# The two tail normalisations of a fused decoder layer: gain products per half, the sum of squares on ScalarE, eight extra matmuls

## The chip, the cores and the metric

The kernel runs on the 8 cores of one Trainium2 chip. Each core computes the output of its own 128 rows of a sequence of 1024 and recomputes what it needs of the rows before them; there is no exchange between cores. The time is device microseconds of the slowest core. A core has five engines that run their own instruction streams and wait for each other by semaphores: TensorE (PE; its weight loads are PEld), VectorE (DVE), ScalarE (ACT), GpSimd (POOL), and SyncE (SP), which issues the DMAs here. Matmuls write PSUM; GpSimd cannot read PSUM.

## What is computed

One layer in float32. The change concerns what comes behind the attention:

```python
mix = (g_a * ret + g_b * nsa) @ w_out[i]
x = x + rms_norm(mix, norm_mix_post[i])

h = rms_norm(x, norm_ffn_pre[i])
u, v = jnp.split(h @ w_ffn_in[i], 2, axis=-1)
f = (jax.nn.silu(u) * v) @ w_ffn_out[i]
x = x + rms_norm(f, norm_ffn_post[i])

gate = jax.nn.sigmoid(rms(x) @ w_ple_gate[i])
x = x + gate * (p[i] @ w_ple[i])
```

`rms_norm(y, g)` is `y * rsqrt(mean(y*y) + 1e-6) * g`, row by row. D_MODEL is 1024, the hidden width of the FFN 2816, `p` has 256 columns.

## The kernel before

**Products in float32 from three passes.** Each operand is split into a high part and a low remainder; a product is three matmuls (`mm3`, lines 310 to 312). One weight unit is 128x1024 float32 (512 KB), two 128-row tiles by 512 columns, so six matmuls of 512 columns. For each unit SyncE loads a stage, ScalarE copies it to `w_hi` (line 291), VectorE subtracts to get `w_lo` (line 299), TensorE multiplies and then gives the pair of buffers back (`S.used`). There are four such pairs (`PAIRS = 4`), so the high part of unit u waits until unit u - 4 has been used. All engines take their instructions strictly in the order in which the program lists them, and the tail's order is written out by hand: `high(act, upto)` and `low(dve, upto)` make the splits up to a given unit at that place of the engine's stream.

**The tail.** The order on TensorE is: `out0`, `out1` (the two column halves of `mix`, in PSUM banks 4 and 5), the FFN (`u0`, `v0`, ... in chunks of 512 hidden columns, with `f00`, `f01`, ... accumulating the two halves of `f` in banks 6 and 7), `ple0` and `ple1` (the two units of `p @ w_ple`, which do not depend on the FFN), then `pg0` and `pg1` (gate, four units each).

**A normalisation (`class Norm`).** `N1` stands between `out1` and `u0`, `N2` between `f51` and `pg0`. Its chain is:

1. ScalarE squares each half out of PSUM with an accumulator (`square_y`, line 1471; each is an ACTIVATE and an ACTIVATION_READ_ACCUMULATOR) into `ss[:, 0]` and `ss[:, 1]`.
2. GpSimd adds the epsilon to the first (line 1497).
3. VectorE adds the two (line 1537).
4. GpSimd raises it to the power -0.5 (line 1499); the result is `rstd`.
5. VectorE, for three parts of the row (columns 0 to 255, 256 to 511, 512 to 1023; `PARTS`): `y = ps * rstd * gain` (line 1524), then `x = x + y` (line 1527). For `N1` the target is `x_pre`, already multiplied by the next norm's gain, and `gain` is the product of both norm vectors; `x` itself is brought up to date later (`update`, lines 1509 and 1512).
6. TensorE transposes each part, 128 columns at a time (line 1554): two, two and four transposes. The third part's four are issued ahead of the unit with tiles 2 and 3.
7. ScalarE copies the transposed part to `t_hi` (line 1487, `own_t_hi` in the trace), VectorE subtracts to get `t_lo` (line 1532, `own_t_lo`); then TensorE can take the first unit.

The division by the new row's own norm is applied later, as a scale on the products, by `rstd[:, 1]`; ScalarE's `square_x` makes its sum.

On VectorE `N1` begins behind the weight splits of `out1` (up to the third unit of `u0`) and the split of `p`; the split of `u0`'s fourth unit stands between `low(1)` and `low(2)` (`meanwhile`). For `N2` the splits up to `pg0`'s first unit are ahead, that of its second unit is in `meanwhile`. On ScalarE, `N2.scalar` (the copies of the transposed parts) stands behind the high parts of all four units of `pg0`.

Of the kernel before, what the change touches and what calls it, by code (L numbers as in the profile page):

```python
# [22 lines left out]
P = 128  # L23
# [298 lines left out]
def project_own(K, pe, name, out, x_hi, x_lo, last=NK - 1, norm=None, after={}):  # L322


    S = K.S
    for u in range(*units_of(S, name)):
        _, tiles, columns = S.U.cut[u]
        n = len(columns)
        if norm is not None:
            norm.tensor(pe, tiles)  # L330
        pe.wait_ge(S.low_made, u + 1)
        for i, k in enumerate(tiles):
            m = mm3(K.nc, out, (x_hi(k), x_lo(k)), S.pair(u, slice(i * n, (i + 1) * n)), k == 0, k == last)
        m.then_inc(S.used, 1)
        if u - units_of(S, name)[0] in after:
            after[u - units_of(S, name)[0]]()
# [1105 lines left out]
class Norm:  # L1442
# [30 lines left out]
    def square_y(self, act, half):  # L1473
        self.y_ready(act, half)
        self.squares(self.spare[:, halves[half]], self.K.ps[:, self.banks[half], :], half).then_inc(self.squared, 1)

    def turned_part(self, n):
# [27 lines left out]
    def update(self, dve, half):  # L1505
# [6 lines left out]
        nc.vector.tensor_tensor(self.x[:, cols], self.x[:, cols], self.y[:, cols], ALU.add).then_inc(self.added, 1)  # L1512

    def vector(self, dve, meanwhile):

        nc, K = self.K.nc, self.K
        x, gain = (self.x, self.post) if self.next_x is None else (self.next_x, self.next_post)

        def add(n):

            part = self.PARTS[n]
            cols, bank, at = slice(part.start * P, part.stop * P), self.banks[part.start // HB], part.start % HB * P
            y = K.ps[:, bank, at:at + (part.stop - part.start) * P]
            nc.vector.scalar_tensor_tensor(out=self.y[:, cols], in0=y, scalar=self.rstd[:, 0:1], in1=gain[:, cols],
                                           op0=ALU.mult, op1=ALU.mult).then_inc(self.scaled, 1)
            dve.wait_ge(self.scaled, self.thirds + n + 1)
            nc.vector.tensor_tensor(x[:, cols], x[:, cols], self.y[:, cols], ALU.add).then_inc(self.summed, 1)

        def low(n):
            part, turned = self.turned_part(n)  # L1530
            dve.wait_ge(self.high, self.thirds + n + 1)
            nc.vector.tensor_tensor(flat(K.t_lo[:, part, :]), turned, flat(K.t_hi[:, part, :]).bitcast(F32), ALU.subtract)\
                .then_inc(self.low, 1)

        dve.wait_ge(self.first_eps, self.nth + 1)
        dve.wait_ge(self.squared, self.thirds + 2)
        nc.vector.tensor_scalar(self.ss[:, 1:2], self.ss[:, 1:2], self.ss[:, 3:4], None, ALU.add).then_inc(self.y_mean, 1)
        dve.wait_ge(self.y_rstd, self.nth + 1)
        add(0)
        add(1)  # L1540
        low(0)
        add(2)
        low(1)
        meanwhile()
        low(2)

    def tensor(self, pe, tiles):

        src = self.x if self.next_x is None else self.next_x
        for n in {0: (0, 1), self.PARTS[0].stop: (2,)}.get(tiles[0], ()):  # L1550
            part, turned = self.turned_part(n)
            pe.wait_ge(self.summed, self.thirds + n + 1)
            for j, k in enumerate(range(part.start, part.stop)):
                m = self.K.nc.tensor.transpose(turned[:, j * P:(j + 1) * P], src[:, k * P:(k + 1) * P], self.K.ident[:])
            m.then_inc(self.turned, 1)
        pe.wait_ge(self.low, self.thirds + 1 + sum(tiles[0] >= part.stop for part in self.PARTS))


class Tail:
    OUT_BANK, H_BANK = (4, 5), (6, 3, 7)  # L1560
    U_BANK, V_BANK, A_BANK, F_BANK = (0, 1), (2, 3), (4, 5), (6, 7)
    LAST = [slice(0, HALF), slice(HALF, HALF + HALF // 2), slice(HALF + HALF // 2, DM)]
    X_BANK, G_BANK, E_BANK = (0, 3, 1), (2, 3), (4, 5)

    def __init__(self, K, A):
# [77 lines left out]
    def scalar(self, act):  # L1643
# [42 lines left out]
        self.N2.square_y(act, 1)  # L1686
        high(act, self.end("ple1") + S.PAIRS)
        self.N2.scalar(act)
# [9 lines left out]
    def vector(self, dve):  # L1698
        nc, K, S = self.nc, self.K, self.K.S
        low = S.split_low  # L1700
        for half in range(2):
            self.split(low, dve, f"out{half}")
        dve.wait_ge(self.p_high, 1)
        nc.vector.tensor_tensor(self.p_lo[:], self.p_in[:], self.p_hi[:].bitcast(F32), ALU.subtract).then_inc(self.p_low, 1)
        dve.wait_ge(self.x_gained, 2)
        self.N1.vector(dve, lambda: low(dve, self.end("out1") + S.PAIRS))
        rstd = self.N1.rstd[:, 1:2]
# [16 lines left out]
        for i in range(FFN_CHUNKS + 1):  # L1724
# [7 lines left out]
            if i:  # L1732
                self.split(low, dve, f"f{i - 1}0")
                if i < FFN_CHUNKS:
                    hidden_low(i)
                self.split(low, dve, f"f{i - 1}1")
        self.N2.vector(dve, lambda: low(dve, self.end("ple0") - 1 + S.PAIRS))
        for name in ("ple0", "ple1", "pg0", "pg1"):
# [9 lines left out]
    def tensor(self, pe):  # L1748
# [4 lines left out]
        for half in range(2):  # L1753
            for u in range(*units_of(S, f"out{half}")):
                pe.wait_ge(S.low_made, u + 1)
                for i, k in enumerate(S.U.cut[u][1]):
                    if half == 0:
                        pe.wait_ge(K.m_low, 1 + sum(k >= part.stop for part in MIX_PARTS))
                    m = mm3(nc, K.ps[:, self.OUT_BANK[half], :], (own[0](k), own[1](k)), S.pair(u, slice(i * HALF, (i + 1) * HALF)),
                            k == 0, k == NK - 1)  # L1760
                m.then_inc(S.used, 1)

        def turn_hidden(i):
# [105 lines left out]
```

## Time and profile before

| | |
|---|---|
| median of 3 runs | 525.23 us (525.13 to 525.70) |
| the profiled execution | 525.03 us |
| its slowest core, span | 523.2 us (cores: 520.2 to 523.2) |
| TensorE busy | 500.9 us, 96% of the span |
| VectorE, ScalarE, GpSimd busy | 69%, 60%, 11% |
| mean granted TensorE clock of the cores | 0.948 to 0.953 |
| moved by DMA | 90.85 MB, mean 174 GB/s |

The span runs from the first to the last instruction of a core; the execution's time is 1.8 us longer. All times in the trace are microseconds from the start of the core's span. "PEclk" is the granted clock as a share of 2.4 GHz. An average over the span says little of a single stage, so the rows below are of the tail. A duration is that of one instruction and instructions of one engine overlap a little: the next may start before the shown end. In the timeline "x2" merges neighbours of one line, and the brackets hold the idle time before an instruction and what ended it.

### The profile page before, as it was taken

Reading aid. Unit: us, or ns where it says so; the run is one execution under the profiler, and the core shown is the slowest. Engines: PE = TensorE matmul, PEld = TensorE weight load, DVE = VectorE, ACT = ScalarE, POOL = GpSimd, SP = SyncE. Lnnn points to the kernel's source line nnn. Section 1 sums busy time; section 2 is a strip of 40 time slices with the busy share of each in tenths; the row PEclk is TensorE's granted clock in tenths of the full one; section 3 lists DMA queues with packets and bytes.
Section 4 is the critical chain, followed back from the end, with each engine's and each line's share of the span. In section 5 each row is a group of like instructions: output and inputs, shape, how many; then the busy total and the mean of one; then the engine's idle time right before and its main releaser. Section 6 shows DMA issues by size and latency. Waiting matters only on the chain.

```text
span 523.2 us, 6995 instructions; the slowest of 8 cores (520.2 to 523.2 us)
## 1 busy us (share of the span) xinstructions
PE 500.9 (96%) x2565; PEld 424.8 (81%) x2565; DVE 359.9 (69%) x530; ACT 314.4 (60%) x481; POOL 58.1 (11%) x72
## 2 busy tenths in 40 slices
PE   8999999999999999998999999999879999999986
PEld 6888788888799888996788888788658788888865
DVE  2703852467727534138799999999887888788885
ACT  4672651457626001137978989788656867767773
POOL 0003000200040000006314114111200000000020
PEclk9999999999999999999999999999988888888887
DMA  7994000688983210207043429763099999999501
GB/s 220 325 328 140 1 0 1 194 263 255 254 261 100 92 41 1 70 0 209 34 160 122 118 85 248 244 202 122 1 286 343 345 317 322 349 348 301 202 1 40
DMA packets 27810, 90.85 MB, mean 174 GB/s; under 512 B 3744, under 2 KB 4384, under 8 KB 27680
## 3 DMA queue, kind: packets, MB, share of 16 engines
q1 hardware_dynamic: 27776, 90.41, 55.0%
q8 instruction: 20, 0.33, 0.3%
q14 instruction: 14, 0.11, 0.1%
HBM read 89.87 MB, written 0.52 MB: 173 GB/s over the span
## 4 chain that ended last, share of the span: by engine, by line
PE 76%; DVE 10%; ACT 7%; issue 3%; DMA 2%; POOL 1%; SPq 0%; DVEq 0%; ACTq 0%; POOLq 0%
PE ps L310 22%; PE ps L311 22%; PE ps L312 21%; PE ps L1392 3%; DVE w_lo L299 3%; DMA stage<-in_weights 2%; ACT w_hi L291 2%; DVE probs_t_lo L1329 2%; PE ps L1404 2%; PE ps L1405 2%; DVE probs L1316 1%; PE ps L1064 1%; ACT probs_t_hi L1278 1%; ACT probs L1266 1%; DVE kz L519 1%
## 5 line engine op out<-in xcount | busy, mean ns | idle before, releaser
L299 DVE TENSOR_TENSOR w_lo<-stage,w_hi 128x1024 fp32r<-128x1024 f32 (+2 forms) x147 | 178.5, 1235 | 36.0 <-ACT w_hi L291 34.6
L291 ACT ACTIVATE w_hi<-stage 128x1024 fp32r<-128x1024 f32 (+2 forms) x147 | 150.9, 1039 | 77.1 <-PE ps L312 67.0
L310 PE MATMUL ps<-w_hi,h_hi 128*128 128x512 f32 (+2 forms) x152 | 55.8, 367 | 1.6 <-DVE w_lo L299 1.6
L311 PE MATMUL ps<-w_lo,h_hi 128*128 128x512 f32 (+2 forms) x152 | 55.2, 363 | 0.0
L312 PE MATMUL ps<-w_hi,h_lo 128*128 128x512 f32 (+2 forms) x152 | 55.1, 362 | 0.0
L310 PE MATMUL ps<-w_hi,own_t_hi 128*128 128x512 f32 x120 | 52.7, 439 | 1.6 <-DVE w_lo L299 1.1
L311 PE MATMUL ps<-w_lo,own_t_hi 128*128 128x512 f32 x120 | 51.7, 431 | 0.0
L312 PE MATMUL ps<-w_hi,own_t_lo 128*128 128x512 f32 x120 | 51.5, 429 | 0.0
L1278 ACT ACTIVATE probs_t_hi<-ps 128x512 fp32r<-128x512 f32 x56 | 32.4, 595 | 14.9 <-PE ps L1405 8.9
L1329 DVE TENSOR_TENSOR probs_t_lo<-ps,probs_t_hi 128x512 fp32r<-128x512 f32 x56 | 37.0, 684 | 4.0 <-ACT probs_t_hi L1278 3.6
L310 PE MATMUL ps<-h_hi,w_hi 128*128 128x512 f32 (+2 forms) x104 | 37.6, 362 | 0.0
L1266 ACT ACTIVATE probs<-probs,least 128x640 f32<-128x640 f32 (+2 forms) x48 | 36.8, 769 | 1.3 <-DVE least L1316 1.3
L311 PE MATMUL ps<-h_lo,w_hi 128*128 128x512 f32 (+2 forms) x104 | 37.5, 360 | 0.0
L312 PE MATMUL ps<-h_hi,w_lo 128*128 128x512 f32 (+2 forms) x104 | 37.5, 360 | 0.0
L1392 PE MATMUL ps<-ident,probs 128*128 128x128 f32 x224 | 32.6, 274 | 4.1 <-DVE probs_t_lo L1329 2.7
L310 PEld LDWEIGHTS ps<-w_hi,h_hi 128*128 128x128 f32 x152 | 28.6, 188 | 6.0 <-DVE w_lo L299 2.4
L310 PEld LDWEIGHTS ps<-w_hi,own_t_hi 128*128 128x128 f32 x120 | 25.9, 215 | 8.7 <-issue 1.5
L312 PEld LDWEIGHTS ps<-w_hi,h_lo 128*128 128x128 f32 x152 | 28.6, 188 | 4.4
L311 PEld LDWEIGHTS ps<-w_lo,h_hi 128*128 128x128 f32 x152 | 28.7, 188 | 3.7
L1392 PEld LDWEIGHTS ps<-ident,probs 128*128 128x128 f32 x224 | 25.5, 140 | 7.4 <-issue 3.8
L312 PEld LDWEIGHTS ps<-w_hi,own_t_lo 128*128 128x128 f32 x120 | 26.0, 216 | 5.4
L311 PEld LDWEIGHTS ps<-w_lo,own_t_hi 128*128 128x128 f32 x120 | 26.0, 217 | 4.9
(232 smaller groups left out, 998.6 us busy)
## 6 DMA issues: line engine op xcount, KB each, us to landing
stage<-in_weights SPq DMA_DIRECT2D x139, 512.0 KB, 13.6
x_rows<-in_x SPq DMA_DIRECT2D x8, 512.0 KB, 13.8
x_turned<-in_x_t SPq DMA_DIRECT2D x7, 512.0 KB, 11.6
stage<-in_weights SPq DMA_DIRECT2D x4, 304.0 KB, 4.4
w1k<-in_w_k SPq DMA_DIRECT2D x1, 1152.0 KB, 10.9
stage<-in_weights SPq DMA_DIRECT2D x2, 384.0 KB, 8.2
x_turned<-in_x_t SPq DMA_DIRECT2D x2, 256.0 KB, 5.5
stage<-in_weights SPq DMA_DIRECT2D x2, 256.0 KB, 6.9
```

What stands on the lines that cost most here:

```text
L291: self.nc.scalar.activation(self.hi[u % self.PAIRS][:, 0:self.U.width(u)], self.stage(u), ACT.Copy)\
L299: self.nc.vector.tensor_tensor(self.lo[u % self.PAIRS][:, 0:w], self.stage(u), self.hi[u % self.PAIRS][:, 0:w].bitcast(F32), ALU.subtract)\
L310: nc.tensor.matmul(out, a[0], b[0], start=start, stop=False)
L311: nc.tensor.matmul(out, a[0], b[1], start=False, stop=False)
L312: return nc.tensor.matmul(out, a[1], b[0], start=False, stop=stop)
L519: nc.vector.tensor_tensor(by_head(self.kz[:, t % 2, :]), by_head(K.ps[:, t, :]), zeta[:, t, :].unsqueeze(2).to_broadcast([P, RH, RDK]), AL ...
L1266: m = nc.scalar.activation(e[:, hh, a:a + size], e[:, hh, a:a + size], ACT.Exp, bias=self.least[:, slot, b, hh:hh + 1], scale=-1.0, accum_ ...
L1278: nc.scalar.activation(self.t_hi[:, i % 2, :], K.ps[:, 4 + i % 2, :], ACT.Copy).then_inc(self.high, 1)
L1329: nc.vector.tensor_tensor(self.t_lo[:, i % 2, :], K.ps[:, 4 + i % 2, :], self.t_hi[:, i % 2, :].bitcast(F32), ALU.subtract)\
L1392: m = nc.tensor.transpose(K.ps[:, 4 + i % 2, col:col + P], self.E[pair % 2][:, hh, a:a + P], K.ident[:])
L1404: nc.tensor.matmul(self.O, v, self.t_hi[:, i % 2, cols], start=(n == 0 and c == 0), stop=False)
L1405: m = nc.tensor.matmul(self.O, v, self.t_lo[:, i % 2, cols], start=False, stop=(n == NBATCH - 1 and c == 1))
```

## The change

- **Gain products per half.** A new function `gain` on VectorE writes `y = ps * gain` (no `rstd`) for a half row, as soon as that half's squares are made. `add(n)` is then one instruction from SBUF, `x = y * rstd + x`, instead of two.
- **The sum of squares on ScalarE.** `square_y(act, 1)` ends with an Identity activation of one column with `ss[:, 3]` as bias; VectorE's one-column add is gone.
- **Order on VectorE.** In `N1` the third `add` comes ahead of `low(0)`; the split of `p` comes between those of `out0` and `out1`; one weight split less stands ahead of the normalisation, and `meanwhile` makes it. In `N2` one split less is ahead, `gain(0)` comes ahead of the split of `pg0`'s first unit, and the third `add` stands between the splits of the second and the third unit.
- **Order on TensorE.** In `N1` all eight transposes come ahead of the first unit; in `N2` the third part's come inside the second unit, behind the three matmuls of tile 2 (`norm.turn(pe, 2)` in `project_own`).
- **Order on ScalarE.** In `N2` the high part of `pg0`'s fourth unit is made behind `N2.scalar` and `square_x`, not ahead of them.
- **Eight matmuls.** Behind `out1` TensorE multiplies `t_hi` by itself (512 columns, into PSUM bank 2, which nobody reads before it is overwritten), eight times (`WARM_STEPS = 8`).

```diff
@@ project_own
         for i, k in enumerate(tiles):
             m = mm3(K.nc, out, (x_hi(k), x_lo(k)), S.pair(u, slice(i * n, (i + 1) * n)), k == 0, k == last)
+            if norm is not None and norm.nth and k == norm.PARTS[0].stop:
+                norm.turn(pe, 2)
@@ Norm.square_y
         self.squares(self.spare[:, halves[half]], self.K.ps[:, self.banks[half], :], half).then_inc(self.squared, 1)
+        if half == 1:
+            act.wait_ge(self.first_eps, self.nth + 1)
+            act.wait_ge(self.squared, self.thirds + 2)
+            self.K.nc.scalar.activation(self.ss[:, 1:2], self.ss[:, 1:2], ACT.Identity, bias=self.ss[:, 3:4]).then_inc(self.y_mean, 1)
@@ Norm
+    def gain(self, dve, half):
+
+        gain = self.post if self.next_x is None else self.next_post
+        self.y_ready(dve, half)
+        dve.wait_ge(self.squared, self.thirds + half + 1)
+        self.K.nc.vector.tensor_tensor(self.y[:, halves[half]], self.K.ps[:, self.banks[half], :], gain[:, halves[half]], ALU.mult)\
+            .then_inc(self.scaled, 1)
+
@@ Norm.vector, add(n)
             part = self.PARTS[n]
-            cols, bank, at = slice(part.start * P, part.stop * P), self.banks[part.start // HB], part.start % HB * P
-            y = K.ps[:, bank, at:at + (part.stop - part.start) * P]
-            nc.vector.scalar_tensor_tensor(out=self.y[:, cols], in0=y, scalar=self.rstd[:, 0:1], in1=gain[:, cols],
-                                           op0=ALU.mult, op1=ALU.mult).then_inc(self.scaled, 1)
-            dve.wait_ge(self.scaled, self.thirds + n + 1)
-            nc.vector.tensor_tensor(x[:, cols], x[:, cols], self.y[:, cols], ALU.add).then_inc(self.summed, 1)
+            cols = slice(part.start * P, part.stop * P)
+            dve.wait_ge(self.scaled, 2 * self.nth + 1 + part.start // HB)
+            nc.vector.scalar_tensor_tensor(out=x[:, cols], in0=self.y[:, cols], scalar=self.rstd[:, 0:1], in1=x[:, cols],
+                                           op0=ALU.mult, op1=ALU.add).then_inc(self.summed, 1)
@@ Norm.vector
-        dve.wait_ge(self.first_eps, self.nth + 1)
-        dve.wait_ge(self.squared, self.thirds + 2)
-        nc.vector.tensor_scalar(self.ss[:, 1:2], self.ss[:, 1:2], self.ss[:, 3:4], None, ALU.add).then_inc(self.y_mean, 1)
+        self.gain(dve, 1)
         dve.wait_ge(self.y_rstd, self.nth + 1)
         add(0)
         add(1)
+        if self.nth == 0:
+            add(2)
         low(0)
-        add(2)
         low(1)
-        meanwhile()
+        meanwhile(0)
+        if self.nth:
+            add(2)
+            meanwhile(1)
         low(2)
@@ Norm.tensor
-        src = self.x if self.next_x is None else self.next_x
-        for n in {0: (0, 1), self.PARTS[0].stop: (2,)}.get(tiles[0], ()):
-            ...
+        if tiles[0] == 0:
+            for n in (0, 1, 2) if self.nth == 0 else (0, 1):
+                self.turn(pe, n)
         pe.wait_ge(self.low, self.thirds + 1 + sum(tiles[0] >= part.stop for part in self.PARTS))
@@ Tail.scalar
         self.N2.square_y(act, 1)
-        high(act, self.end("ple1") + S.PAIRS)
+        high(act, self.end("ple1") + S.PAIRS - 1)
         self.N2.scalar(act)
@@ Tail.vector
-        for half in range(2):
-            self.split(low, dve, f"out{half}")
+        self.split(low, dve, "out0")
         dve.wait_ge(self.p_high, 1)
         nc.vector.tensor_tensor(self.p_lo[:], self.p_in[:], self.p_hi[:].bitcast(F32), ALU.subtract).then_inc(self.p_low, 1)
+        low(dve, self.end("out1") + S.PAIRS - 2)
         dve.wait_ge(self.x_gained, 2)
-        self.N1.vector(dve, lambda: low(dve, self.end("out1") + S.PAIRS))
+        self.N1.gain(dve, 0)
+        self.N1.vector(dve, lambda n: low(dve, self.end("out1") + S.PAIRS - 1))
...
-                self.split(low, dve, f"f{i - 1}1")
-        self.N2.vector(dve, lambda: low(dve, self.end("ple0") - 1 + S.PAIRS))
+                if i < FFN_CHUNKS:
+                    self.split(low, dve, f"f{i - 1}1")
+        low(dve, self.end("ple0") - 3 + S.PAIRS)
+        self.N2.gain(dve, 0)
+        low(dve, self.end("ple0") - 2 + S.PAIRS)
+        self.N2.vector(dve, lambda n: low(dve, self.end("ple0") - 1 + n + S.PAIRS))
@@ Tail.tensor, behind out1
+        for _ in range(self.WARM_STEPS):
+            nc.tensor.matmul(K.ps[:, self.V_BANK[0], :], K.t_hi[:, 0, :], flat(K.t_hi[:, 0:HB, :]), start=True, stop=True)
```

`turn(pe, n)` is the loop that stood in `Norm.tensor`: it waits for the part's add, transposes its tiles and reports `turned`.

## Rows read from the trace of the kernel before

**Rows 1.** First line of the profile page.

```profile
span 523.2 us, 6995 instructions; the slowest of 8 cores (520.2 to 523.2 us)
```

**Rows 2.** Core 0 by stretch: busy us of PE, PEld, DVE, ACT, POOL; PEclk; DMA.

```profile
366.00:372.00 6.00, 3.96 (x28) 3.31 (x28) 5.59 (x10) 3.21 (x6) 3.98 (x2) 1.00 0.00 1
372.00:384.40 12.40, 11.98 (x52) 9.34 (x52) 10.11 (x14) 9.45 (x13) 0.54 (x1) 1.00 0.36 105
384.40:387.90 3.50, 0.00 (x0) 0.00 (x0) 2.64 (x6) 1.67 (x4) 0.57 (x1) 1.00 0.89 304
387.90:395.00 7.10, 6.76 (x19) 5.04 (x20) 4.95 (x9) 2.31 (x4) 0.00 (x0) 0.52 0.98 305
400.00:407.00 7.00, 7.00 (x28) 5.81 (x27) 6.80 (x9) 3.85 (x4) 0.00 (x0) 0.81 0.99 341
```

**Rows 3.** Timeline of core 0, first normalisation: start, duration, instruction, [idle before <-releaser].

```profile
384.93 0.19 ACT L1471 ACTIVATION_READ_ACCUMULATOR squares<-ps 128x1 f32 x1
...
386.01 0.21 DVE L1537 TENSOR_SCALAR n_mix_ss<-n_mix_ss 128x1 f32<-128x1 f32 x1
386.30 0.57 POOL L1499 TENSOR_TENSOR n_mix_rstd<-n_mix_ss,power 128x1 f32<-128x1 f32 x1 [2.12 <-DVE n_mix_ss L1537]
386.91 0.48 DVE L1524 SCALAR_TENSOR_TENSOR y<-ps,n_mix_rstd,row_ffn_pre 128x256 f32<-128x256 f32 x1 [0.69 <-POOL n_mix_rstd L1499]
...
387.90 0.52 PE L1554 MATMUL ps<-ident,x_pre 128*128 128x128 f32 x2 [3.51 <-DVE x_pre L1527]
...
388.46 0.38 ACT L1487 ACTIVATE own_t_hi<-ps 128x256 fp32r<-128x256 f32 x1 [2.39 <-PE ps L1554]
...
388.88 0.42 DVE L1532 TENSOR_TENSOR own_t_lo<-ps,own_t_hi 128x256 fp32r<-128x256 f32 x1 [0.17 <-ACT own_t_hi L1487]
389.22 0.74 DVE L1524 SCALAR_TENSOR_TENSOR y<-ps,n_mix_rstd,row_ffn_pre 128x512 f32<-128x512 f32 x1
...
389.35 0.80 PE L310 MATMUL ps<-w_hi,own_t_hi 128*128 128x512 f32 x1
...
395.26 0.40 PE L310 MATMUL ps<-w_hi,own_t_hi 128*128 128x512 f32 x1
...
396.63 0.39 PE L310 MATMUL ps<-w_hi,own_t_hi 128*128 128x512 f32 x1
```

**Rows 4.** Timeline of core 0, second normalisation and the first gate units.

```profile
502.26 1.06 ACT L291 ACTIVATE w_hi<-stage 128x1024 fp32r<-128x1024 f32 x1 [0.51 <-PE ps L312]
...
504.10 0.55 PE L310 MATMUL ps<-w_hi,own_t_hi 128*128 128x512 f32 x1 [0.58 <-DVE own_t_lo L1532]
...
507.04 0.52 PE L310 MATMUL ps<-w_hi,own_t_hi 128*128 128x512 f32 x1 [0.55 <-DVE w_lo L299]
...
508.06 1.99 ACT L291 ACTIVATE w_hi<-stage 128x1024 fp32r<-128x1024 f32 x2
...
509.13 0.52 PE L310 MATMUL ps<-w_hi,own_t_hi 128*128 128x512 f32 x1 [0.25 <-DVE w_lo L299]
...
510.79 0.43 PE L310 MATMUL ps<-w_hi,own_t_hi 128*128 128x512 f32 x1
```

**Rows 5.** What ScalarE's weight copies waited for, 372 to 523: us, times, longest.

```profile
ACT w_hi L291 <- PE ps L312: 21.8, 44, 1.0
```

**Rows 6.** ScalarE's groups by form: count, busy us, mean ns, idle before.

```profile
L1663 ACT ACT_TABLE_LOAD x1 | 1.3, 1283 | 0.0
...
L449 ACT ACTIVATE woken<-warm 128x1 f32<-128x1 f32 x1 | 0.2, 203 | 0.0
```

**Rows 7.** Core 5, one stretch before the tail.

```profile
249.30:252.70 3.40, 3.40 (x13) 3.01 (x14) 1.98 (x8) 3.40 (x7) 0.99 (x1) 0.51 0.26 98
```

**Rows 8.** Timeline of core 5's TensorE, first and third unit behind the first normalisation.

```profile
core 5 of [0, 1, 2, 3, 4, 5, 6, 7], span 522.8 us
...
389.88 0.80 PE L310 MATMUL ps<-w_hi,own_t_hi 128*128 128x512 f32 x1
...
394.68 0.50 PE L310 MATMUL ps<-w_hi,own_t_hi 128*128 128x512 f32 x1
```

More of the change, by code:

```diff
@@ L1512, in update @@
         nc.vector.tensor_tensor(self.x[:, cols], self.x[:, cols], self.y[:, cols], ALU.add).then_inc(self.added, 1)
+    def gain(self, dve, half):
[4 more added lines that the diff above has]
+            .then_inc(self.scaled, 1)
     def vector(self, dve, meanwhile):
         nc, K = self.K.nc, self.K
-        x, gain = (self.x, self.post) if self.next_x is None else (self.next_x, self.next_post)
+        x = self.x if self.next_x is None else self.next_x
         def add(n):
             part = self.PARTS[n]
-            cols, bank, at = slice(part.start * P, part.stop * P), self.banks[part.start // HB], part.start % HB * P
-            y = K.ps[:, bank, at:at + (part.stop - part.start) * P]
-            nc.vector.scalar_tensor_tensor(out=self.y[:, cols], in0=y, scalar=self.rstd[:, 0:1], in1=gain[:, cols],
-                                           op0=ALU.mult, op1=ALU.mult).then_inc(self.scaled, 1)
-            dve.wait_ge(self.scaled, self.thirds + n + 1)
-            nc.vector.tensor_tensor(x[:, cols], x[:, cols], self.y[:, cols], ALU.add).then_inc(self.summed, 1)
+            cols = slice(part.start * P, part.stop * P)
+            dve.wait_ge(self.scaled, 2 * self.nth + 1 + part.start // HB)
+            nc.vector.scalar_tensor_tensor(out=x[:, cols], in0=self.y[:, cols], scalar=self.rstd[:, 0:1], in1=x[:, cols],
+                                           op0=ALU.mult, op1=ALU.add).then_inc(self.summed, 1)
         def low(n):
@@ L1540, in vector, with turn @@
         add(1)
+        if self.nth == 0:
+            add(2)
         low(0)
-        add(2)
         low(1)
-        meanwhile()
+        meanwhile(0)
+        if self.nth:
+            add(2)
+            meanwhile(1)
         low(2)
-    def tensor(self, pe, tiles):
-        src = self.x if self.next_x is None else self.next_x
-        for n in {0: (0, 1), self.PARTS[0].stop: (2,)}.get(tiles[0], ()):
[L1551 to L1555, printed above, removed]
+    def turn(self, pe, n):
+        src = self.x if self.next_x is None else self.next_x
+        part, turned = self.turned_part(n)
+        pe.wait_ge(self.summed, self.thirds + n + 1)
+        for j, k in enumerate(range(part.start, part.stop)):
+            m = self.K.nc.tensor.transpose(turned[:, j * P:(j + 1) * P], src[:, k * P:(k + 1) * P], self.K.ident[:])
+        m.then_inc(self.turned, 1)
+    def tensor(self, pe, tiles):
+        if tiles[0] == 0:
+            for n in (0, 1, 2) if self.nth == 0 else (0, 1):
+                self.turn(pe, n)
         pe.wait_ge(self.low, self.thirds + 1 + sum(tiles[0] >= part.stop for part in self.PARTS))
@@ L1563 @@
     X_BANK, G_BANK, E_BANK = (0, 3, 1), (2, 3), (4, 5)
+    WARM_STEPS = 8
     def __init__(self, K, A):
```

## The prediction

> **What bounds the kernel now.** I read the spans by core first: the metric is the slowest core, core 0 at 523.2 us in the profiled execution [rows 1]. That execution took 525.03 us, 1.8 more than its span, and the median of the runs shown is 525.23, 0.2 more; I keep both offsets. Next the table of stretches around the first normalisation of the tail [rows 2]. TensorE is dense at clock 1.00 up to 384.4, then stands still for 3.5 us, and then runs 7.1 us at clock 0.52, about the 1.2 GHz level, though it is busy. From 400 to the end it has 0.81 and is busy without a hole. So TensorE sets the end, the tail's only large losses are that pause and the half clock behind it, and a microsecond won there stays won if nothing behind it is late. Then the timeline of the pause for the chain that ends it [rows 3], and the same for the second normalisation [rows 4]. Weights are no bound: in the whole tail ScalarE's copies of weight units waited for TensorE to give back buffers (44 times, 21.8 us) and for no DMA [rows 5].
>
> **First normalisation, chain.** The second half's accumulator read starts at 384.93 and takes 0.19. The one-column sum of the halves is VectorE's and stands behind a weight split and the split of p, so it starts at 386.01, 0.9 us after its operand. GpSimd's power starts at 386.30 and takes 0.57; the first scale-and-gain starts at 386.91 (0.48), the add follows, and TensorE's transposes start at 387.90 [rows 3].
>
> After the change ScalarE sums directly behind the read. No row shows ScalarE's Identity; the nearest is a one-column copy, 0.20 us [rows 6]. From below it is about the 0.19 of an accumulator read; from above 0.20 plus a table load of 1.28 [rows 6], because no Identity runs here and a new function brought loads elsewhere. I take 0.20: Copy and Square run in this stretch without a load. The Trainium skill (ScalarE: Activation LUTs, "Table sets: the hidden batching unit") says that cheap functions, identity among them, sit in every set; by it the load is nil. Then: sum done 385.35, power 385.45 to 386.02, first add 386.06. The gain product is already in `y`, made by `gain(0)` and `gain(1)` from PSUM (about 0.7 each: half a row takes 0.74 with a scalar operand, a quarter row 0.42 without [rows 3]; both fit ahead of 386.0, the second from 385.15 on, since the weight split moved behind them frees 1.2 us). What is left for a quarter is one instruction from SBUF: 0.42 to 0.48 by the PSUM rows, I take 0.48. TensorE gets it at 386.6 instead of 387.90, 1.3 us sooner.
>
> From first transposes to first product it is 1.45 us today (387.90, ScalarE 388.46, VectorE 388.88, product 389.35) [rows 3]. Now VectorE does the second quarter and the half row (0.4 and 0.65) ahead of `low(0)`, so that one starts at 387.6, not 387.5, and the first product at **388.1: 1.25 us sooner**. All eight transposes fall into this wait. Queued behind ScalarE's new wait for its own sum are only the copy of one weight unit, 0.25 us later and not needed until 391, and the copies of the transposes. The weight split put behind `low(1)` runs 388.3 to 389.5; its unit is read at 390.9. Cover 1.4 us.
>
> **First normalisation, clock.** The eight added matmuls need nothing new: 512 columns, at full clock 1.37/6 = 0.228 each (395.26 to 396.63 [rows 3]), together 1.8 us. They start as the last product of the mix ends (384.3) and are over at 386.1, ahead of the operand at 386.6, so they delay nothing. The standstill of 3.5 becomes 0.5 us, and then eight transposes in 1.5 us. The only tail stretch before which the clock fell is the empty one; in the last rounds of attention TensorE was busy 3.96 us of 6.00, made of small matmuls, and kept 1.00 [rows 2]. Against it: core 5 also had 0.51 from 249.3 on, where no engine had stood still long [rows 7]. I expect no fall. The first two units then take 2 x 1.37 + 0.12 = 2.86 us; today they take 389.35 to 395.26 = 5.91, transposes included [rows 3]. **Saved 3.05.** If the clock falls all the same, nothing of it.
>
> **The 0.81 clock.** It came at about 400 here [rows 2]. If it comes at the same product, the lead of 1.25 + 3.05 = 4.3 us stays 4.3. If it comes at the same time, 4.3 us more of the work run at full clock, each worth 0.16 more: 5.0. If it comes with the first product (388.1), 7.5 us more than in the first case run at 0.81, losing 0.16 each: 4.3 - 1.2 = 3.1. I take 4.3. [...]
>
> **Second normalisation.** Two units of p fill TensorE here until 502.0, so its transposes cannot start before that, however early the add is. Today ScalarE then spends 502.26 to 503.3 on a weight copy, so the first product is at 504.10 [rows 4]. That copy moves behind `square_x`. New order: transposes 502.05, ScalarE 502.6 (0.56 later, as in [rows 3]), `low(0)` 503.0, product 503.5; the unit ends 505.2. VectorE waits for `low(0)` and `low(1)`, then splits the next weight unit 503.7 to 504.9, adds the half row to 505.5, splits the next to 506.7. TensorE starts the second unit at 505.2 (507.04 now [rows 4]) and does the third part's transposes after three products, at 506.0. ScalarE copies them at 506.7 (the 0.56 and two more transposes), VectorE makes `low(2)` 507.3 to 508.0, the third unit starts at 508.1 (509.13 now). A lead of 1.0 to 1.8 us; but the fourth unit's high part has not been copied. It stands behind `square_x`: 507.2 to 508.2 squares, 508.2 to 509.3 copy, 1.2 split, product at 510.6 to 510.7. Today it is at 510.79 [rows 4]. **Saved 0.1**; bounds: 1.0 if that copy were made in time, 0.6 lost if copy, split and their order each slip 0.2 to 0.3.
>
> **Sum.** Core 0: 1.25 + 3.05 + 0.1 = 4.4, span 518.8. But the slowest core may change. Core 5 (span 522.8) was only shortly at half clock here: 389.88 to 394.68 for the same two units [rows 8], 4.80, saving 1.94; with 1.25 and 0.1 that is 3.3, span 519.5, and its early fall at 249.3 stays [rows 7]. One core of eight had that in this execution, so I let the slowest be between 518.8 and 519.5, nearer the upper: 519.3, plus 1.8 is 521.1, and against the median **521.2 us** (0.8% less).
>
> **Rivals.**
> - The 0.81 comes with the first product. [...] Against: 372 to 384.4. Price 1.2: 522.4.
> - The clock falls anyway on the core that sets the end. For: core 5 at 249.3, and the eight transposes are little work. Against: attention's last rounds. Left is 1.35: 523.9.
> - Slower: the clock falls later and longer. Today the 6.8 us at half clock on core 0 begin at 388, and in their first 1.4 us no product was ready anyway: they cost 3.05. If the thin stretch 386.1 to 388.1 brings a fall that starts under dense products and lasts, each microsecond of it costs 0.5. At 8.8 us the 4.4 are gone, from 10.9 us on the kernel is slower by over 0.2%; at 12 us 526.8. Against: on core 0 the half clock lasted under 7.1 us behind a longer pause [rows 2].
> - The table load is there: 1.28 in both chains, the transposes are back at 387.9 and 3.3 us lie between added matmuls and products, so the clock may fall too: 524.9, no difference.
> - The change does nothing: the second chain gives back what the first wins. It would take over 4 us lost behind TensorE's second pause, where I find at most 0.6; 525.2.
>
> **Numbers.** Forecast 0.60 (own range 520.3 to 522.0: time or product at which 0.81 comes, 0.7 down; core 5's case, 0.6 up), early 0.81 0.20, fall anyway 0.12, slower 0.03, table load 0.03, nothing 0.02. The range takes the early 0.81 whole and part of the fall: 519.9 to 523.2. About 0.2% (1.05 us) is what a measurement can tell from no change; faster 0.60 + 0.20 + 0.11 = 0.91, within 0.05, slower 0.04.
>
> **What would show it.** Pause between the last mix product and the first transposes filled up to 0.5 us; granted clock 1.00 from 384 to about 395 on core 0; first FFN product near 388.1, third unit's near 391.0; power on GpSimd starting within 0.4 us of the accumulator read; no table load beside Identity. Second place: first gate product 0.6 sooner, fourth unit's no sooner than 0.1 to 0.2, with ScalarE's copy behind the squares as its releaser. The prediction is wrong if the clock shows 0.5 after 386, if 0.81 begins before 393, or if the fourth unit of the gate comes over 0.5 us later, counted from the first product of the tail, than before.

## The result and the profile after

The changed kernel took **508.88 us** (median of ten executions, seven of them 507.98 to 510.88), the kernel before 525.08 beside it. The ratio is 0.9688 (95% interval 0.9671 to 0.9705). The gain is 16.2 us where 4 were forecast, and 508.88 lies 11 us below the range: the prediction was wrong. In three of the ten (532 to 565 us) cores 4 to 7, or two of them, sat at a clock of about 0.81 for much longer than the tail; the medians here are over all executions, the ratios leave such ones out.

The first two rows of the page are to be read against [rows 1] and against the tail of [rows 2]: the span, and the granted clock in tenths, 40 slices of the span.

```profile
span 509.1 us, 7015 instructions; the slowest of 8 cores (505.7 to 509.1 us)
...
PEclk9999999999899999999999999999999999999999
```

The profiled execution took 510.88 us. All slices but one read 9, also those behind the first normalisation, where the kernel before had 0.52 and then 0.81 to the end [rows 2]. The 8 is a short half clock of this core (3) at 135 us, far ahead of the tail; the next slowest cores span 506.6.

The same stretches as in [rows 2], now of core 3: busy us of PE, PEld, DVE, ACT, POOL, then PEclk and the DMA's share and GB/s.

```profile
375.00:384.00 9.00, 8.71 (x40) 6.97 (x41) 7.01 (x12) 6.67 (x9) 0.00 (x0) 1.00 0.14 51
384.00:387.00 3.00, 3.00 (x15) 2.49 (x14) 3.00 (x4) 2.68 (x5) 0.68 (x1) 1.00 1.09 306
387.00:390.90 3.90, 3.16 (x18) 2.07 (x16) 3.40 (x8) 2.81 (x7) 0.73 (x2) 1.00 0.91 301
390.90:400.00 9.10, 9.10 (x43) 7.55 (x41) 8.70 (x9) 6.49 (x7) 0.00 (x0) 1.00 1.01 310
400.00:407.00 7.00, 6.51 (x29) 5.07 (x29) 6.49 (x8) 4.15 (x6) 0.23 (x2) 1.00 0.99 353
```

TensorE has no empty stretch, and the clock stays 1.00. From 400 to 407 it is busy 6.51 us, where it had been 7.00 at 0.81 [rows 2]: at full clock something else starts to bind.

The timeline of core 3 through the first normalisation answers to [rows 3]. Columns: start, duration, instruction, idle time before and its releaser.

```profile
386.91 1.98 PE L1788 MATMUL ps<-own_t_hi 128*128 128x512 f32 x8
387.00 0.68 DVE L1525 TENSOR_TENSOR y<-ps,row_ffn_pre 128x512 f32<-128x512 f32 x1
387.61 0.19 ACT L1473 ACTIVATION_READ_ACCUMULATOR squares<-ps 128x1 f32 x1
...
387.89 0.29 ACT L1481 ACTIVATE n_mix_ss<-n_mix_ss 128x1 f32<-128x1 f32 x1
387.90 0.69 DVE L1525 TENSOR_TENSOR y<-ps,row_ffn_pre 128x512 f32<-128x512 f32 x1 [0.22 <-ACT squares L1473]
...
388.27 0.57 POOL L1505 TENSOR_TENSOR n_mix_rstd<-n_mix_ss,power 128x1 f32<-128x1 f32 x1 [1.11 <-ACT n_mix_ss L1481]
388.87 1.54 DVE L1538 SCALAR_TENSOR_TENSOR x_pre<-y,n_mix_rstd,x_pre 128x256 f32<-128x256 f32 x3 [0.28 <-POOL n_mix_rstd L1505]
389.41 0.84 PE L1566 MATMUL ps<-ident,x_pre 128*128 128x128 f32 x4 [0.52 <-DVE x_pre L1538]
...
390.88 0.48 PE L310 MATMUL ps<-w_hi,own_t_hi 128*128 128x512 f32 x1
```

The sum on ScalarE starts 0.09 behind the accumulator read and takes 0.29, with no table load beside it; the power starts 0.38 later. The eight matmuls take 1.98 and leave 0.52 idle. The last product of `out1` starts at 386.69 here; the kernel before had 384.01 for it on core 0. Counted from there, the transposes come at 2.72 (3.89 before), the first product at 4.19 (5.34), the third unit at 7.02 (11.25).

The second normalisation on core 3, against [rows 4]:

```profile
489.27 0.83 PE L1566 MATMUL ps<-ident,x_own 128*128 128x128 f32 x4
490.64 0.50 PE L310 MATMUL ps<-w_hi,own_t_hi 128*128 128x512 f32 x1 [0.54 <-DVE own_t_lo L1544]
...
494.17 1.05 ACT L1473 ACTIVATE squares<-x_own 128x1024 f32<-128x1024 f32 x1
495.05 0.50 PE L310 MATMUL ps<-w_hi,own_t_hi 128*128 128x512 f32 x1 [0.71 <-DVE own_t_lo L1544]
495.20 3.89 ACT L291 ACTIVATE w_hi<-stage 128x1024 fp32r<-128x1024 f32 x4
...
497.65 0.47 PE L310 MATMUL ps<-w_hi,own_t_hi 128*128 128x512 f32 x1 [0.95 <-DVE w_lo L299]
```

The fourth unit (497.65) waits 0.95 for its low part; its high part stands behind the squares, as foretold.

**Where the 16 us are.** On core 0 the work from the third unit to the last product of `ple` took 106.5 us before (395.26 to 501.73) and takes 95.2 now (390.71 to 485.93): 11.3 less for the same products. On other chips the kernel before ran some or all of its executions without the 0.81, at 512 to 517 us. So the 16 us are some 12 for the 0.81 (525.1 to about 513) and 4 for the rest of the change. The experiments ask what brings the 0.81, and which part of the change keeps it off.

### The profile page after: what moved, and what is told of

Its sections match the earlier page's. It is cut to its first block, busy times and chain, and to the rows that moved or that the text cites. A ratio compares the mean times of both kernels' runs of the same rounds, so it can differ in the third digit from the quotient of the medians.

```text
span 509.1 us, 7015 instructions; the slowest of 8 cores (505.7 to 509.1 us)
## 1 busy us (share of the span) xinstructions
PE 486.9 (96%) x2573; PEld 411.3 (81%) x2573; DVE 357.8 (70%) x526; ACT 314.2 (62%) x483; POOL 57.1 (11%) x72
## 4 chain that ended last, share of the span: by engine, by line
PE 71%; DVE 13%; ACT 8%; DMA 4%; issue 3%; POOL 1%; SPq 0%; ACTq 0%; DVEq 0%; POOLq 0%
PE ps L310 20%; PE ps L312 20%; PE ps L311 20%; DVE w_lo L299 4%; PE ps L1394 3%; ACT w_hi L291 3%; DVE probs_t_lo L1331 2%; DMA stage<-in_weights 2%; PE ps L1406 2%; PE ps L1407 2%; DMA x_turned<-in_x_t 2%; DVE probs L1318 2%; PE ps L1066 1%; ACT probs_t_hi L1280 1%; ACT probs L1268 1%
## 5 line engine op out<-in xcount | busy, mean ns | idle before, releaser
L310 PE MATMUL ps<-w_hi,own_t_hi 128*128 128x512 f32 x120 | 47.8, 399 | 3.6 <-DVE w_lo L299 2.3
L311 PE MATMUL ps<-w_lo,own_t_hi 128*128 128x512 f32 x120 | 46.8, 390 | 0.0
L312 PE MATMUL ps<-w_hi,own_t_lo 128*128 128x512 f32 x120 | 46.8, 390 | 0.0
L310 PEld LDWEIGHTS ps<-w_hi,own_t_hi 128*128 128x128 f32 x120 | 22.5, 188 | 10.9 <-DVE w_lo L299 3.0
L494 DVE TENSOR_TENSOR x_split_lo<-x_rows,x_split_hi 128x512 fp32r<-128x512 f32 x14 | 9.6, 691 | 26.6 <-ACT x_split_hi L440 26.6
L312 PEld LDWEIGHTS ps<-w_hi,own_t_lo 128*128 128x128 f32 x120 | 22.5, 188 | 4.8
```

The lines of the kernel that those rows point to most:

```text
L310: nc.tensor.matmul(out, a[0], b[0], start=start, stop=False)
L311: nc.tensor.matmul(out, a[0], b[1], start=False, stop=False)
L312: return nc.tensor.matmul(out, a[1], b[0], start=False, stop=stop)
```

## Experiments

They ran on four chips, called A to D here, each beside the kernel before. Theory A: the half clock behind the pause brings the 0.81. Its rivals: the standstill of TensorE itself brings it; where in the program TensorE is brings it; or the chip alone decides. The expectations state each in numbers. "Pairs" are cores 0-1, 2-3, 4-5, 6-7: both cores of a pair showed the 0.81 or neither, told from their mean clocks over the whole span (a core at 0.81 from 400 to the end has about 0.95).

### The two parts apart

```diff
# chain_only, from the changed kernel (warm4: WARM_STEPS = 4)
-    WARM_STEPS = 8
+    WARM_STEPS = 0
# warm_only, from the kernel before (warm_only15: 15)
+        for _ in range(8):
+            nc.tensor.matmul(K.ps[:, self.V_BANK[0], :], K.t_hi[:, 0, :], flat(K.t_hi[:, 0:HB, :]), start=True, stop=True)
```

> The changed kernel without the eight added matmuls; all the rest as changed. TensorE then stands still for about 2.5 us (last product at about 384, transposes 2.7 us later) instead of 0.5. Theory A (the 0.81 clock, which the kernel before had from about 400 to the end, is brought by the fall to half clock of several cores at once and the return from it, and so by the standstill): the granted clock falls to 0.5 behind the pause on most cores, 0.81 follows within some 12 us and stays to the end; time 521 to 524 us. Theory B (the shortened chain and its order are enough, the eight matmuls do little): 509 to 511 us, no 0.81. My sum without any 0.81 theory: chain 1.25 us, fall not avoided, 523.9.

> The kernel before plus the eight matmuls and nothing else. They fill 1.8 of the 3.5 us of standstill. Theory A: where the clock does not fall, no 0.81 comes, and the time is 510 to 513 us (1.3 us of chain more than the changed kernel); where it falls on several cores, 0.81 follows and it is 521 to 525. Theory B: the 0.81 stays whatever the clock does at the pause, 522 to 525 us.

On chip A `chain_only` took 522.6 us (ratio 0.9936, 0.9916 to 0.9956), `warm_only` 524.47 (0.9986, 0.9975 to 0.9997): 2.9 and 1.0 us of gain by the medians, where the two together give 16. Core 1 of `chain_only`, by stretch:

```profile
372.00:384.50 12.50, 11.79 (x52) 9.33 (x52) 10.51 (x15) 9.28 (x13) 0.60 (x1) 1.00 0.34 106
384.50:387.00 2.50, 0.16 (x2) 0.01 (x1) 1.99 (x5) 2.13 (x5) 0.80 (x2) 1.00 1.06 297
387.00:396.50 9.50, 9.28 (x43) 7.47 (x44) 9.23 (x11) 6.48 (x8) 0.00 (x0) 1.00 1.00 307
398.00:407.00 9.00, 8.88 (x34) 7.04 (x33) 7.90 (x9) 6.15 (x8) 0.78 (x2) 0.81 1.03 344
```

This core stood still for 2.3 us and never had the half clock, yet went to 0.81 with the other seven at 397. Cores 1, 4 and 7 all did so; core 0 of the same execution fell to the half clock first and arrived at the same 0.81:

```profile
386.00:390.00 4.00, 3.77 (x13) 2.97 (x13) 4.00 (x6) 1.25 (x3) 0.00 (x0) 0.57 1.03 308
390.00:396.50 6.50, 6.50 (x30) 5.38 (x29) 4.85 (x5) 5.08 (x5) 0.00 (x0) 1.00 0.99 318
398.00:407.00 9.00, 8.85 (x34) 7.03 (x33) 7.90 (x9) 6.15 (x8) 0.78 (x2) 0.81 1.02 350
```

So the half clock is not needed for the 0.81, and Theory A falls. In `warm_only` TensorE stood still for 1.7 us, not 3.5, and all eight cores of the profiled execution went to 0.81 all the same.

> The changed kernel with four added matmuls instead of eight: TensorE stands still for about 1.6 us (8 matmuls: 0.5 to 0.7; none: 2.5). In the runs so far the 0.81 clock came on pairs of cores (0 and 1, 2 and 3, ...), on all of them or on some. Theory B' (the step in load behind a standstill brings it, with a chance that grows with the standstill): some pairs of some executions get it, fewer than without added matmuls; an execution in which one pair has it takes 521 to 523 us, one without 509 to 510; median anywhere between. Theory A (the half clock brings it): it comes only where the granted clock of a core of the pair fell to half, and with a 1.6 us standstill hardly any falls: 509 to 510 us.

`warm4` ran on chip C: seven of its ten executions took 510.2 to 513.7 us, median 512.7, beside 512.84 (0.9982, 0.9965 to 1.0). Theory A's 509 to 510 was missed: in the profiled execution four of eight cores fell to the half clock, behind a standstill of 1.7 us. C shows no 0.81 for the kernel before, yet two executions of `warm4` (521.2 us each) had one pair with it. In the kept trace no core has it, so whether these pairs had the half clock first is not known.

### The same kernels on other chips

> The changed kernel itself, once more, beside the kernel before on one chip. In the last four runs the kernel before took 512.8 us and not 525, and no core showed 0.81 in its tail: they were on another chip. If the 0.81 of the tail belongs to the chip, then on a chip without it the two kernels differ by my sum without the 0.81: 512.8 to 508.7, ratio 0.991 to 0.992; on a chip with it the ratio is again about 0.969.

> Without the eight added matmuls, again beside the kernel before. On a chip without 0.81 in the tail: the chain's 1.25 us and the second normalisation's 0.1 to 0.5 stay, the fall to half clock stays on most cores: 511 to 512 us, ratio 0.997. On a chip with 0.81: as in the first run of it, 0.993, with 0.81 on most pairs.

> The kernel before plus the eight matmuls, again. On a chip without 0.81 in the tail: the clock still falls on five or six of eight cores, so the slowest core gains little, 511.5 to 512.8 us, ratio 0.998 to 1.0. On a chip with 0.81: as in the first run of it, 0.9986.

On chip B the kernel before took 512.2 to 515.0 us in three of sixteen executions, without the 0.81, and 523.5 or more in the others. The changed kernel took 509.05 (508.45 to 509.35). Against the three the ratio is 0.990 (0.9867 to 0.9932): **without the 0.81 the change is worth 4 to 5 us, near the sum of the prediction's steps (4.4)**. `chain_only` had one execution without it, 510.48, and three at 521.5 to 528.5; `warm_only` five of seven at 511.6 to 511.8.

### A pause elsewhere

If the place counted and not the pause, a pause in the middle of the changed kernel's FFN should bring nothing. TensorE waits there for two long products on GpSimd, whose result goes into a tile that nobody reads again.

```diff
# pause_mid, from the changed kernel (FILL = 0; filled: 18; thin: 36, of 32 columns); the two products on GpSimd are left out here
+                if i == 2:
+                    for _ in range(self.FILL):
+                        nc.tensor.matmul(K.ps[:, self.V_BANK[1], :], K.t_hi[:, 0, :], flat(K.t_hi[:, 0:HB, :]), start=True, stop=True)
+                    pe.wait_ge(self.held, 2)
```

> The changed kernel with a pause put into the middle of the FFN: ahead of the second chunk's down products TensorE waits for two 128x1024 products on GpSimd (2.4 us each) that start when the products before it are done. The result is not touched. Theory A: the granted clock falls to half behind this pause and 0.81 follows within some 12 us and stays to the end; 5 us of pause, 2 to 3.5 of half clock and about 0.14 of the remaining 50 us: 521 to 525 us. Theory B (0.81 is tied to the order of work around the first normalisation, or to how long the tail's load has lasted): 5 us of pause and 2 to 3.5 of half clock, no 0.81: 515 to 518 us.

Chip A, core 0, by stretch:

```profile
427.00:433.00 6.00, 3.82 (x17) 2.81 (x15) 5.84 (x6) 4.18 (x5) 2.10 (x1) 1.00 1.01 302
433.00:440.00 7.00, 3.44 (x9) 2.75 (x10) 1.71 (x1) 0.44 (x1) 3.38 (x2) 0.51 0.97 315
440.00:443.00 3.00, 3.00 (x17) 2.48 (x16) 1.92 (x2) 2.07 (x4) 0.00 (x0) 1.00 0.98 341
444.00:460.00 16.00, 16.00 (x63) 13.23 (x62) 13.24 (x13) 11.24 (x12) 0.00 (x0) 0.81 0.99 338
```

Up to 431 this is the changed kernel at 1.00, under the full load of the tail for some 40 us. TensorE then stands still for 5.7 us. The 0.81 is back on all eight cores 7 to 13 us behind that pause (443 to 448, the two cores of a pair within 0.3 us of each other) and lasts to the end. Six executions took 525.2 to 529.5 us, median 525.8 (1.0016, 0.9996 to 1.0037, against the kernel before); in the other five some pairs were at 0.81 for longer or from earlier on, 530 to 568 us. That is 17 us more than the changed kernel for a pause of under 6. The first normalisation's place in the program is not what brings the 0.81: on chip A a pause elsewhere does. The pause halts ScalarE and VectorE as well, so it does not say whose standstill counts.

> The bare pause of 5 us in the middle of the FFN, beside the filled one on the same chip. Theory B' (TensorE's standstill and the restart behind it bring 0.81 on a pair of cores, with a chance that depends on the chip): on a chip where the kernel before shows 0.81 on most pairs, most pairs show it here, from about 445 on, 525 us; where the kernel before shows none, none here, 518 us.

> The bare pause once more, beside the filled one. Where the kernel before shows 0.81 on most pairs of cores: most pairs at 0.81 from about 445 on, 525 us. Where it shows it on none: 517.6 us as in the run before.

The same kernel on chip D, core 0:

```profile
434.00:440.40 6.40, 4.05 (x10) 3.21 (x11) 0.50 (x1) 1.06 (x1) 2.25 (x1) 0.50 0.99 312
444.00:460.00 16.00, 16.00 (x74) 13.24 (x73) 14.86 (x14) 12.80 (x14) 0.00 (x0) 1.00 1.01 336
```

The half clock comes and the 0.81 does not; 74 matmuls pass in the 16 us, not 63. 517.62 us on D (1.0086, 1.0063 to 1.0109) and 518.6 on C (1.0093, 1.0065 to 1.0121), 7 to 8 us less than on A. So the half clock does not suffice either, and the chip has a say.

> As pause_mid (the changed kernel, 5 us in the middle of the FFN in which ScalarE, VectorE and the order of products wait for GpSimd), but TensorE does 18 matmuls of 512 columns on resident tiles meanwhile, 4.1 us, and stands still for under 1 us. Their result is not used. If TensorE's own standstill brings the half clock and the 0.81: neither comes, 513.5 to 514.5 us (the changed kernel's 508.9 plus the 5 us). If the rest of the core standing still is enough (ScalarE and VectorE stop as well): 0.81 comes on some or all pairs, 520 to 523 us.

> The pause of 5 us in the middle of the FFN with 18 matmuls of 512 columns in it, again. On a chip without 0.81 in the tail: as in the first run, 515.7 us. On a chip with it: if TensorE's own standstill is what brings 0.81, it stays away as in the changed kernel: 513.5 to 516 us, ratio 0.980; if ScalarE and VectorE stopping is enough: 0.81 from about 445 on, 520 to 523 us.

> The same pause with 18 matmuls in it. If TensorE's own standstill counts: no pair or hardly one at 0.81 on a chip where the bare pause has it on most, 514.5 to 516 us. If ScalarE and VectorE stopping is enough: as many pairs as with the bare pause.

> The filled pause beside it. TensorE's standstill as the cause: 0.81 on none or few pairs where the bare pause has it on most, 514.5 to 516 us. The whole core's standstill as the cause: as many pairs as with the bare pause, 520 to 523 us.

> As pause_mid_fill, but with 36 matmuls of only 32 columns each in the pause: TensorE is issued to for most of it but streams few columns. If it is work in the array that counts, it behaves as the bare pause did: half clock behind it, 0.81 on most pairs, 524 to 527 us. If being issued to is enough, as with the full matmuls: 513 to 515 us.

Core 4 of the filled pause on chip D, then core 0 of the thin one on C:

```profile
432.00:438.00 6.00, 4.38 (x19) 3.31 (x19) 3.19 (x3) 0.46 (x1) 4.87 (x2) 1.00 0.97 300
438.00:460.00 22.00, 22.00 (x102) 18.15 (x102) 18.49 (x17) 17.18 (x18) 0.00 (x0) 1.00 1.00 338
```

```profile
429.00:434.40 5.40, 4.42 (x39) 4.24 (x37) 4.31 (x4) 1.35 (x2) 4.75 (x2) 1.00 1.00 314
434.40:441.20 6.80, 6.01 (x17) 4.76 (x17) 1.23 (x1) 1.06 (x1) 0.73 (x1) 0.50 0.99 310
```

With 18 matmuls of 512 columns, which leave 1.6 us idle, the clock holds in every kept trace (B, C, D); with 36 of 32 columns it falls on all eight cores, though TensorE is busy for 4.4 of the 5.4 us shown. Filled: 515.72 and 515.85 us on C (1.0052, 1.0035 to 1.0069; 1.004, 1.0021 to 1.0059), 515.84 on D (1.0056, 1.0034 to 1.0078), 515.44 on B (1.0016, 0.9996 to 1.0037). Thin: 517.17 on C (1.0095, 1.0075 to 1.0115). The filled runs are 1 to 2 us above the 513.5 to 514.5 first expected, and the thin one is below its 524 to 527, as C brought no 0.81 to it. No filled run came on chip A, so that filling *this* pause keeps the 0.81 off there was not shown.

> The changed kernel with a pause of some 5 us ahead of the second group of attention queries (about 160 to 200 us from the start), by twelve one-column products on GpSimd that TensorE waits for. If any pause of TensorE with dense work behind it brings 0.81, it comes some 12 us later and stays for 300 us or more: over 545 us. If it takes the tail's load (all engines and the weights' DMA at 340 GB/s), only the 5 us and 1.7 to 3.4 of half clock are added: 515 to 518 us.

`pause_early` (TensorE idle for 5.9 us from about 126.6 us, on chip C: 518.38 us, 1.0106, 1.0089 to 1.0123) brought a half clock and no 0.81 in its profiled execution. In one of its four (526.56 us) a pair had a mean of 0.948, as with the 0.81 in the tail, and not the 300 us of it that an early pause was expected to bring. Its added products write 0.25 over the exponent -1 that a later step uses, so its output is not the layer's. As C never showed the 0.81 in the kernel before, it tells nothing on whether an early pause could bring it.

### Pairs of cores with the 0.81 in the tail

| kernel | TensorE idle in the tail, us | A | B | C | D |
|---|---|---|---|---|---|
| before | 3.5 | 73 of 76 | 29 of 64 | 0 of 112 | 0 of 52 |
| chain_only | 2.3 | 9 of 16 | 3 of 16 | | |
| warm_only | 1.7 | 24 of 40 | 2 of 28 | | |
| warm4 | 1.7 | | | 2 of 40 | |
| changed | 0.5 | | 0 of 16 | | |
| copy_ahead (below) | 0.5 | 1 of 20 | | | 0 of 16 |
| pause_mid | 5.7 | 32 of 44 | | 0 of 28 | 0 of 16 |
| pause_mid, filled | 1.6 | | 3 of 40 | 3 of 60 | 0 of 16 |
| pause_mid, thin | 1.8, in pieces | | | 0 of 12 | |
| pause_early | 0.5 (5.9 at 126) | | | 1 of 16 | |
| warm_only15 (below) | near 0 | | | | 0 of 40 |

Pairs with a lower mean, so at 0.81 for longer than the tail, are in the second number and not in the first: on A 2 of the kernel before, 2 of `warm_only`, 1 of `copy_ahead` and 7 of `pause_mid`, on B 2 of the kernel before and 1 of `chain_only`, on C 2 each of `warm4`, `pause_mid` and the filled one. The eleven executions of the changed kernel beside the first result (chip not given) add 0 of 44, with five such pairs and a sixth at a mean of 0.98.

The time is the slowest core's, so one pair of the four is enough to lose the gain: all four executions of `chain_only` on A had one, though only 9 of 16 pairs did. On A and B the pairs get fewer as TensorE stands still for less. Of the 32 pairs of `pause_mid` on A, 29 have means of 0.960 to 0.968, which is 0.81 from about 440 on, behind the new pause. Chip C does not fit: there the 0.81 came to none of 152 pairs of the kernel before and the bare and the thin pause, and to 6 of 116 of `warm4`, `pause_early` and the filled pause, which idle for less. The six pairs of the filled pause (three on B, three on C) have means of 0.947 to 0.953, by which their 0.81 lasted some 130 to 145 us (an estimate) and began ahead of that pause. What brought these is open. In every kernel here all eight cores have the same standstill at nearly the same place of their spans, so whether a core's own pause or the common one counts was not tested.

### Bridging alone, longer, and one step more

> The kernel before plus fifteen added matmuls, 3.4 us: they end as its transposes begin, so TensorE does not stand still at all, while the chain is as long as before. If the standstill is the cause: no half clock and no 0.81 behind the first normalisation; against the kernel before without 0.81 (512.8) it saves the 3.05 us of half clock alone: 509.5 to 510.3 us, the same on every chip. If the shorter chain is needed: 0.81 on as many pairs as the kernel before.

Fifteen matmuls in the kernel before cover the pause: on chip D no core fell behind the first normalisation. It still took 513.98 us (1.0005, 0.9985 to 1.0025), not 509.5 to 510.3. Core 3's second normalisation, and what its weight copies waited for:

```profile
491.27 0.44 PE L1554 MATMUL ps<-ident,x_own 128*128 128x128 f32 x2 [1.30 <-DVE x_own L1527]
```

```profile
ACT w_hi L291 <- DMA stage<-in_weights: 2.8, 6, 0.6
```

At clock 1.00 the two units of p ahead of it end sooner and cover less of its chain: TensorE waits 0.66 to 0.70 us there on the other seven cores, where at 0.81 it did not wait. Three cores (3, 6 and 7) fell to the half clock there. They are the three whose weight copies waited most for the DMA (2.8, 1.4 and 0.8 us, 0.4 or less on the others); the five that waited 0.66 us and had no such delay did not fall. With the 1.8 us beyond the span these five come to 510.1 to 511.4, near the expectation. So bridging without the shorter chain was not enough on D, and late weights had a part in it.

```diff
# copy_ahead, from the changed kernel
+            if n == 2 and ahead is not None:
+                ahead()                      # in Norm.scalar, ahead of the third part's copy
-        self.N2.scalar(act)
+        self.N2.scalar(act, lambda: high(act, self.end("ple1") + S.PAIRS))
```

> The changed kernel with the high part of the gate's fourth unit copied by ScalarE between the second and the third transposed part, in the 3.1 us in which ScalarE waits there, instead of behind the squares. If that copy is what the fourth unit waits for (0.95 us of TensorE idle there in the profile), it starts 0.9 to 1.1 us sooner and the kernel ends as much sooner: 507.9 us against 508.9. If VectorE's splits are the bound there, under 0.3 us.

> The changed kernel with the high part of the gate's fourth unit copied ahead, again: 508.0 to 508.4 us whatever the chip, ratio to the kernel before 0.967 where that has the 0.81 clock and 0.991 where it has not.

This takes the copy that made the fourth gate unit late ahead of the squares. Chip A, core 7, TensorE: first, third and fourth gate unit.

```profile
488.49 0.50 PE L310 MATMUL ps<-w_hi,own_t_hi 128*128 128x512 f32 x1 [0.54 <-DVE own_t_lo L1546]
...
492.89 0.50 PE L310 MATMUL ps<-w_hi,own_t_hi 128*128 128x512 f32 x1 [0.72 <-DVE own_t_lo L1546]
...
494.38 0.40 PE L310 MATMUL ps<-w_hi,own_t_hi 128*128 128x512 f32 x1
```

The fourth unit starts without a wait, 5.89 us behind the first, not 7.01. The kernel took 508.19 us (0.9666, 0.965 to 0.9683) on A, beside a kernel before with the 0.81, with two of five executions at 520.7 and 524.6, one pair of cores low in each; and 509.74 on D (0.9938, 0.992 to 0.9956), beside one without, where 508.0 to 508.4 was expected. It beats the kernel before on both; 508.19 against the changed kernel's 508.88 is from different sets, so that it beats that one too is not shown. On D ScalarE's weight copies wait for something new (what, us, times, longest; core 2):

```profile
ACT w_hi L291 <- PE ps L312: 7.7, 25, 0.8
...
ACT w_hi L291 <- DMA stage<-in_weights: 4.9, 10, 0.7
```

## Why the prediction was wrong

**The step that failed** is "The 0.81 clock": "It came at about 400 here", with the choices same product, same time or with the first product, 4.3, 5.0 or 3.1. In all three it comes. That it would stay away was not among them, nor among the rivals, and that is 12 of the 16 us. The evidence, 12.4 us up to 384.4 at 1.00 [rows 2], was used only to doubt that the 0.81 comes sooner. The trace says more: on core 0 all of the first 384 us pass at 1.00, and the 0.81 appears 12 us behind TensorE's only long standstill in the tail. The runs show the link on chip A: a pause put elsewhere brings it 7 to 13 us later (`pause_mid`), shorter idle stretches bring it to fewer pairs of cores (73 of 76 at 3.5 us, 24 of 40 at 1.7, 1 of 20 at 0.5), and it needs no half clock (`chain_only`, core 1). How a standstill brings it, and why not on every chip, stays open. Theory A, which I went in with, fell both ways.

By the Trainium skill (TensorE: Matmul & The Clock Gate, "What's actually happening") a peak-current limit takes a whole die to 13/16 once a third core of that die runs dense matmuls, and holds it while the load lasts. The level agrees. The rest differs: all eight cores ran 95 us dense at 1.00 in the changed kernel, and where the 0.81 came it came by pairs. The measurement decides.

**Chain, first normalisation: held.** Transposes, first product and third unit were forecast 2.6, 4.1 and 6.95 us behind the last `out1` product and came at 2.72, 4.19 and 7.02. The sum was 0.29, not 0.20; no table load.

**Half clock avoided: held.** No core fell there; 4.2 us saved up to the third unit, where 4.3 were summed.

**Second normalisation: the times held, the gain did not.** First gate product 1.66 behind the last `ple` product (1.77 forecast, 2.37 before); the fourth unit 8.67 (8.9 forecast, 9.06 before), for the reason given. But the kernel before is at 0.81 there. `warm_only` on B has the old second normalisation at 1.00; core 0, last `ple` product and fourth unit:

```profile
488.06 0.39 PE L312 MATMUL ps<-w_hi,p_split_lo 128*128 128x512 f32 x1
...
496.68 0.40 PE L310 MATMUL ps<-w_hi,own_t_hi 128*128 128x512 f32 x1
```

That is 8.62 us, so at equal clock the new order (8.67) wins nothing up to the fourth unit; the 0.4 us seen against [rows 4] come from the clock. `copy_ahead` brought the fourth unit 1.1 us forward on A, near the bound of 1.0.

**"Weights are no bound" held only while the clock was 0.81.** In the kernel before, products start every 0.263 us at 0.81, against 0.228 at full clock [rows 3]. The 0.81 lasted 101.8 us up to the last `ple` product, so the clock alone would give 101.8 x (1 - 0.228/0.263) = 13.5; 11.3 came. Most of the rest is here (changed kernel, core 0, columns as above):

```profile
398.00:440.00 42.00, 40.38 (x179) 31.82 (x178) 38.47 (x38) 33.98 (x37) 0.78 (x2) 1.00 1.00 330
```

TensorE is idle for 1.6 us, where at 0.81 it was idle for 0.05 (402 to 440), with VectorE at 38.5 of 42 and the DMA full. On core 3 two such waits are for low parts made by VectorE:

```profile
406.61 0.50 PE L310 MATMUL ps<-w_hi,own_t_hi 128*128 128x512 f32 x1 [0.49 <-DVE w_lo L299]
...
408.86 0.50 PE L310 MATMUL ps<-w_hi,own_t_hi 128*128 128x512 f32 x1 [0.59 <-DVE w_lo L299]
```

**The slowest core: too small.** I let a core with an early fall of its own end 0.7 behind core 0, and took 0.5 of it. The profile shows one: core 3, 3.4 us at half clock from 135.2, ends 2.5 us behind the next.

**What stays open.** Whether filling alone keeps the 0.81 off on a chip like A, what brought it to six pairs of the less idle kernels on C, whether TensorE's own standstill, its core's or that of all eight counts, why the kernel before shows it nearly always on A, in half of the pairs on B and never on C and D, and what the longer 0.81 is that three of the changed kernel's executions show without any pause of this kind.

## What to carry to other kernels

A reduced clock that lasts to the end of a program is a quantity to be explained, not a background: look for the last standstill of TensorE ahead of it, and price a bridge both with and without the whole stretch behind it. Bridge and shorten together, since on chip A each alone gave 3 us or less of 16, and check every later pause, whose cover shrinks as the clock rises. Compare with the kernel before on the same chip: the same change was worth 3.1% beside executions with the 0.81 and 1.0% beside those without.

## What the runs showed of the hardware that was not expected

- The 0.81 came by pairs of cores: in no execution did one core of a pair show it in its mean clock without the other. In the profiled executions on A it followed the end of a standstill of 1.7 to 5.7 us in the tail by 7 to 14 us and lasted to the end.
- Four chips differed for one program, the kernel before: 73 of 76, 29 of 64, 0 of 112 and 0 of 52 pairs.
- The half clock and the 0.81 are separate: cores had either without the other.
- Thirty-six matmuls of 32 columns across a pause of 5 us did not hold the clock; 18 of 512 columns did.
- ScalarE's Identity on one column took 0.29 us and brought no table load.
